# Expert sums: VectorE's addition of an older group's second slot stands in front of the newest group's dot products, not behind them

## The chip, the cores and the metric

The kernel runs on one core of a Trainium2 chip. The metric is the device time of the whole program in microseconds (us); lower is better. The engines are TensorE (PE), VectorE (DVE), ScalarE (ACT), GpSimd (POOL) and SyncE (SP). Each works through its own instructions in order, and they wait for one another by semaphores only.

## The reference, cut to what matters

Two layers of mixers over 512 latent tokens and 256 context tokens. Behind the mixers of each layer stands an expert layer (PEER): each token picks 128 experts (8 heads with 16 each) and adds up their value rows, each weighted by a gate and by the GELU of a dot product:

```python
def block(args):
    xb, eb, gb = args
    a = jax.nn.gelu(jnp.einsum('tkd,td->tk', u_tab[eb], xb), approximate=False)
    return jnp.einsum('tk,tkd->td', gb * a, v_tab[eb])
```

There are 16384 experts in a layer; an expert's `u` and `v` rows have 1024 fp32 numbers each.

## The kernel before

**Units and groups.** A unit is one tile of 128 tokens in one layer; there are ten, numbered u0 to u9. For each of its 128 experts GpSimd issues one indirect DMA, which fetches for each of the 128 tokens the `u` and the `v` row of one expert (128 x 2048 fp32, 1.05 MB) into a slot. Two slots make a group (`GS = 2`), so a unit has 64 groups and the program 640. The ring has 8 slots (`RS = 8`), that is 4 groups.

**What happens to group k.** VectorE waits for each slot's gather and forms the dot product of its `u` half with the tokens (two `tensor_tensor_reduce`, L2318; in the trace each is a CUSTOM_DVE_ANT_0 row and a small accumulator read). ScalarE then makes GELU, weights and a small diagonal matrix for each slot (L1694 to L1700) and signals `diag`. TensorE multiplies the `v` half by that matrix and so adds it to the unit's sum in PSUM (L930).

**Groups with a slot beside.** For 83 of the 640 groups (`BESIDE`) TensorE adds only the first slot. VectorE adds the second: XP = slot's `v` half x weight + XP (L2329, SCALAR_TENSOR_TENSOR; L2327 for the first such slot of a unit). It waits for `diag` of that group first and signals `beside` behind. These groups are the ones whose turn falls into stages that are heavy on TensorE: 9 in the projections of layer 0 for the latent tokens (`qkv`), 15 in `mlp`, 10 in `mc` and 21 in `merge` after it; in layer 1 three in `q`, 4 in `mc` and 21 in `merge` of the last pair of tiles.

**When a slot is free.** Before GpSimd gathers group k+4 it waits until group k has left the ring: `slots_free` from TensorE and, for these groups, `beside` from VectorE too:

```python
pool.wait_ge(s("slots_free"), (n - RS) // GS + 1)
if BESIDE[(n - RS) // GS]:
    pool.wait_ge(s("beside"), N_BESIDE[(n - RS) // GS])
```

**The order of the work.** The mixers are cut into stages and steps. `walk` goes over them on each engine and calls `group(i)` for i = 0, 1, 2, ... between the steps, at places that a table of quotas sets and that are the same on all engines. At place i VectorE forms the dot products of group i, ScalarE works on group i-1, TensorE on group i-2 (`LAG_PE = 2`), and VectorE's addition for a group beside is that of group i-2. At the end of each phase a barrier lets TensorE, ScalarE and VectorE wait for one another (`phase_end`, L1720 on VectorE); in `merge`, TensorE waits for VectorE's last mixing step (`mt_done`, L2180) before it goes on to the output projection. The weights of the stages (`in_w_in`, `in_w_mix`) come through a ring of three slots, loaded from SP's queue over the same 16 DMA engines as the gathers.

Of the kernel before, what the change touches and what calls it, by code (L numbers as in the profile page):

```python
# [9 lines left out]
D, SEQ, CTX, DEPTH, P = 1024, 512, 256, 2, 128  # L10
# [18 lines left out]
GROUPS = PH * TOPK // GS  # L29
LAG_ACT, LAG_PE, LAG_TAIL = 1, 2, 3  # L30
# [141 lines left out]
PSEQ = [item for _, items, _ in SEGMENTS for item in items]  # L172
# [50 lines left out]
def added_groups():  # L223

    flags = []
    for i, item in enumerate(PSEQ):
        if item is not None:
            flags.append(4 <= item[1] < GROUPS - 4 and STAGE_AT[i + LAG_PE] in ADDED_STAGES)
    return flags, list(itertools.accumulate(int(f) for f in flags))


BESIDE, N_BESIDE = added_groups()
# [44 lines left out]
def build(nc, io):  # L277
    fp32, u32 = mybir.dt.float32, mybir.dt.uint32
    ALU, ACT, AX = mybir.AluOpType, mybir.ActivationFunctionType, mybir.AxisListType
    es = ExitStack()  # L280
    with es:
# [6 lines left out]
        def sem(name):  # L288
            return es.enter_context(nc.semaphore(name))
# [3 lines left out]
        def s(name):  # L293
            if name not in S:
                S[name] = sem(name)
            return S[name]

        def view(base, shape, parts=P):
            n = int(np.prod(shape))
            ap = sbuf[0:parts, base:base + n]  # L300
            if len(shape) == 2:
                return ap.rearrange("p (a b) -> p a b", a=shape[0])
            if len(shape) == 3:
                return ap.rearrange("p (a b c) -> p a b c", a=shape[0], b=shape[1])
            return ap
# [6 lines left out]
        def keep(n):  # L312
            at[0] += n
            return at[0] - n
# [39 lines left out]
        XP = view(keep(D), [D])  # L354
        ACTS, GELU, WGT = (view(keep(16), [16]) for _ in range(3))
# [3 lines left out]
        RING = view(RING_AT, [RS, 2 * D])  # L359
# [93 lines left out]
        def slots(u, g):  # L453

            first = u * PH * TOPK + g * GS
            return [(n, n % RS, n % 16, (g * GS + i) // TOPK, (g * GS + i) % TOPK) for i, n in enumerate(range(first, first + GS))]
# [1250 lines left out]
        def _(dve):  # L1707
            V_ = nc.vector
            TT, TSC, STT = V_.tensor_tensor, V_.tensor_scalar, V_.scalar_tensor_tensor
            cnt = defaultdict(int)  # L1710

            def nxt(name, by=1):
                cnt[name] += by
                return cnt[name]
# [593 lines left out]
                yield  # L2308

            def group(i):  # L2310
                item = PSEQ[i]
                if item is not None:
                    u, g = item
                    if g == 0:
                        dve.wait_ge(s(f"xt_in{u % 2}"), 16 * (u // 2 + 1))
                    for n, sl, c, h, k in slots(u, g):
                        dve.wait_ge(gathered[sl], 16 * (n // RS + 1))
                        V_.tensor_tensor_reduce(out=RING[:, sl, 0:D], in0=RING[:, sl, 0:D], in1=XT[:, u % 2, :], scale=1.0, scalar=0.0,  # L2318
                                                op0=ALU.mult, op1=ALU.add, accum_out=ACTS[:, c:c + 1])
                    dve.drain().then_inc(s("dots"), 1)  # L2320
                late = PSEQ[i - LAG_PE] if i >= LAG_PE else None
                if late is not None and BESIDE[late[0] * GROUPS + late[1]]:
                    j = late[0] * GROUPS + late[1]
                    n, sl, c, h, k = slots(*late)[1]
                    dve.wait_ge(s("diag"), j + 1)
                    if not any(BESIDE[late[0] * GROUPS:j]):
                        TSC(XP, RING[:, sl, D:2 * D], WGT[:, c:c + 1], None, ALU.mult).then_inc(s("beside"), 1)  # L2327
                    else:
                        STT(XP, RING[:, sl, D:2 * D], WGT[:, c:c + 1], XP, ALU.mult, ALU.add).then_inc(s("beside"), 1)  # L2329
                tail = PSEQ[i - LAG_TAIL] if i >= LAG_TAIL else None  # L2330
                if tail is not None and tail[1] == GROUPS - 1:
                    u = tail[0]
                    dve.wait_ge(s("summed"), u + 1)
                    if UNITS[u][1] in (0, CT):
                        dve.wait_ge(s("g2_in"), nxt("g2_in", 64))
                    TT(XP, psum[:, 0:D], G2P, ALU.mult).then_inc(s("acc_out"), 1)
                    dve.drain()
                    dve.wait_ge(s("xp_in"), 64 * (u + 1))
                    TT(XT[:, u % 2, :], XT[:, u % 2, :], XP, ALU.add)
                    dve.drain().then_inc(s("added"), 1)  # L2340

            XS_IN = {}
            n = 0
            for stages, _, _ in SEGMENTS:
                for kind, l, pairs in stages:
                    n += 32 * len(NORM_AT.get((l, pairs), ())) if kind == "route" else 0
                    for p in pairs if kind in ("norm1", "merge") else ():
                        n += 32
                        XS_IN[l, p] = n
            walk(dict(norm1=norm1, qkv=qkv, kv=qkv, q=qkv, da=da, mlp=mlp, ml=ml, ml_back=ml, ml_on=ml, mc=mc, edge=edge, mln=mln, merge=merge, route=route, final=final), group)  # L2350


# [61 lines left out]
```

## Time and profile before

| | us |
|---|---|
| median of three runs (5303.41 to 5306.64) | 5304.95 |
| the profiled execution's own time | 5302.89 |
| its span, first to last instruction | 5301.1 |
| TensorE busy | 3919.9 (74%) |
| VectorE busy | 2878.4 (54%) |
| ScalarE busy | 1709.3 (32%) |
| GpSimd busy | 1457.7 (27%) |
| mean granted TensorE clock | 0.855 of full speed |
| moved by DMA | 1712.53 MB, 323 GB/s on average |

No engine is busy all the time: the shares are averages over stages with different limits, so the stretches in which groups with a slot beside fall are read one by one. Line numbers (L...) are those of the kernel before.

### The profile page before, as it was taken

Reading aid. Unit: us, or ns where it says so; the run is one execution under the profiler, and the core shown is the slowest. Engines: PE = TensorE matmul, PEld = TensorE weight load, DVE = VectorE, ACT = ScalarE, POOL = GpSimd, SP = SyncE. Lnnn points to the kernel's source line nnn. Section 1 sums busy time; section 2 is a strip of 40 time slices with the busy share of each in tenths; the row PEclk is TensorE's granted clock in tenths of the full one; section 3 lists DMA queues with packets and bytes.
Section 4 is the critical chain, followed back from the end, with each engine's and each line's share of the span. In section 5 each row is a group of like instructions: output and inputs, shape, how many; then the busy total and the mean of one; then the engine's idle time right before and its main releaser. Section 6 shows DMA issues by size and latency. Waiting matters only on the chain.

```text
span 5301.1 us, 61468 instructions
## 1 busy us (share of the span) xinstructions
PE 3919.9 (74%) x21152; PEld 2352.9 (44%) x21152; DVE 2878.4 (54%) x6732; ACT 1709.3 (32%) x4654; POOL 1457.7 (27%) x1295
## 2 busy tenths in 40 slices
PE   5998687889976886676576667897667997655555
PEld 3676554656743553333232335676234664211111
DVE  1313767666568446765455443334676457844454
ACT  1210237342533534333322322221235343322222
POOL 0000022222222333333343341000332233345453
PEclk8899899889988998787788788798788998777677
DMA  6346477778998999999999995125987999899998
GB/s 252 143 159 244 158 272 272 277 279 315 407 371 324 384 420 384 400 393 381 383 420 392 409 420 221 65 95 214 383 358 262 350 391 381 329 421 421 402 421 352
DMA packets 265337, 1712.53 MB, mean 323 GB/s; under 512 B 37600, under 2 KB 39232, under 8 KB 77632
## 3 DMA queue, kind: packets, MB, share of 16 engines
q0 software_dynamic: 184320, 1342.26, 63.1%
q1 hardware_dynamic: 80704, 366.33, 18.5%
q8 instruction: 167, 2.74, 0.2%
q14 instruction: 146, 1.20, 0.1%
HBM read 1690.46 MB, written 17.92 MB: 322 GB/s over the span
## 4 chain that ended last, share of the span: by engine, by line
PE 39%; DMA 27%; DVE 18%; ACT 5%; issue 4%; POOL 3%; DVEq 2%; ACTq 2%; SPq 0%; PEldq 0%; POOLq 0%; PEld 0%
PE psum L540 25%; DMA arena<-in_uv,arena 24%; PE psum L930 9%; DVE arena L2318 7%; POOL arena L1313 3%; DVE arena L2221 1%; DVE arena L2214 1%; PE psum L485 1%; DVE arena L2215 1%; DMA arena<-in_norm_g 1%; DMA arena<-in_w_ada 1%; ACT arena L1410 1%; PE psum L729 1%; PE psum L728 1%; PE psum L557 1%
## 5 line engine op out<-in xcount | busy, mean ns | idle before, releaser
L1313 POOL DMA_INDIRECT arena<-in_uv,arena x1280 | 1453.8, 1136 | 3806.1 <-PE psum L930 2204.7
L2318 DVE CUSTOM_DVE_ANT_0 arena<-arena 128x1024 f32<-128x1024 f32 x1280 | 1551.3, 1225 | 1202.2 <-DMA arena<-in_uv,arena 1142.7
L930 PE MATMUL psum<-arena 64*64 64x512 f32 x9576 | 1476.0, 743 | 913.7 <-ACTq L1701 824.1
L540 PE MATMUL psum<-arena 128*128 128x256 f32 (+2 forms) x8480 | 1971.0, 390 | 155.3 <-DVEq L1720 104.1
L540 PEld LDWEIGHTS psum<-arena 128*128 128x128 f32 (+1 forms) x8480 | 1625.0, 196 | 599.4 <-issue 182.4
L930 PEld LDWEIGHTS psum<-arena 64*64 64x64 f32 x9576 | 360.6, 156 | 1793.4 <-ACTq L1701 1155.4
L1694 ACT ACTIVATE arena<-arena 128x2 f32<-128x2 f32 x640 | 131.0, 205 | 1600.2 <-DVEq L2320 1585.3
L1700 ACT ACTIVATE arena<-arena 128x64 f32<-128x64 f32 x1197 | 356.2, 341 | 45.3 <-issue 1.0
L1697 ACT ACTIVATE arena<-arena 128x1 f32<-128x1 f32 x1280 | 307.4, 287 | 46.9 <-issue 3.1
L485 PE MATMUL psum<-arena 128*128 128x128 f32 (+1 forms) x680 | 117.1, 323 | 167.2 <-DVE arena L1781 45.3
L1694 ACT ACT_TABLE_LOAD x158 | 202.7, 1283 | 41.0 <-DVEq L2320 37.3
L485 PEld LDWEIGHTS psum<-arena 128*128 128x128 f32 (+1 forms) x680 | 91.0, 168 | 217.1 <-issue 64.2
L2329 DVE SCALAR_TENSOR_TENSOR arena<-arena 128x1024 f32<-128x1024 f32 x79 | 101.5, 1285 | 9.9 <-issue 0.5
L1593 ACT ACT_TABLE_LOAD x68 | 87.2, 1283 | 58.7 <-PE psum L540 49.8
L2318 DVE DVE_READ_ACCUMULATOR2_ANT arena<- 128x1 f32 x1280 | 105.6, 82 | 0.0
L628 PE MATMUL psum<-arena 64*128 64x256 f32 (+1 forms) x288 | 67.6, 588 | 37.9 <-ACT arena L1410 22.9
L2211 DVE MAX8 arena<-arena 128x8 f32<-128x128 f32 (+1 forms) x240 | 59.7, 290 | 65.8 <-ACT arena L1632 53.2
L1389 ACT ACTIVATE arena<-psum 128x256 f32<-128x256 f32 x68 | 26.1, 384 | 208.7 <-PE psum L540 208.6
L643 PE MATMUL psum<-arena 128*128 128x128 f32 x416 | 63.7, 306 | 36.2 <-ACT arena L1419 36.2
L1351 ACT ACTIVATE arena<-arena 128x1024 f32<-128x1024 f32 x22 | 23.2, 1055 | 208.2 <-DVEq L2193 193.5
L1752 DVE TENSOR_TENSOR arena<-psum,arena 2x384 f32<-2x384 f32 x32 | 17.7, 553 | 115.1 <-PE psum L557 88.1
L2014 DVE SCALAR_TENSOR_TENSOR arena<-psum,arena 128x128 f32<-128x128 f32 x80 | 22.6, 344 | 105.4 <-PE psum L729 105.1
(207 smaller groups left out, 2449.3 us busy)
## 6 DMA issues: line engine op xcount, KB each, us to landing
arena<-in_w_in SPq DMA_DIRECT2D x92, 1024.0 KB, 7.5
arena<-in_w_mix SPq DMA_DIRECT2D x88, 768.0 KB, 8.2
arena<-in_w_ada SPq DMA_DIRECT2D x32, 1536.0 KB, 11.0
arena<-in_w_wq SPq DMA_DIRECT2D x40, 1152.0 KB, 9.4
arena<-in_w_mix SPq DMA_DIRECT2D x24, 1024.0 KB, 5.4
arena<-in_w_wo SPq DMA_DIRECT2D x20, 1024.0 KB, 8.6
arena<-in_uv,arena POOLq DMA_INDIRECT x1280, 10.9
arena<-ada_rows SPq DMA_DIRECT2D x15, 512.0 KB, 5.6
```

The costliest lines, as they stand in the source:

```text
L485: return mm(out, in_, IDENT[0:n, 0:n], start=True, stop=True, is_transpose=True)
L540: ins = mm(out, a, b, start=(i == 0), stop=(i == last))
L628: ins = mm(psum[:, 1024 + m * 1024 + a:1024 + m * 1024 + b], qt[rows, h, i * P:(i + 1) * P], KT[rows, h, a:b], start=True, stop=True)
L643: ins = mm(psum[:, 3840:3840 + P], wt[:, kt * P:(kt + 1) * P], V[:, kt, h * P:(h + 1) * P], start=(kt == 0), stop=(kt == nk - 1))
L930: ins = mm(psum[o, r_ * 512:r_ * 512 + 512], DIAG[rows, c, :], RING[rows, sl, D + half * 512:D + (half + 1) * 512], start=first, stop=last ...
L1313: pool.indirect_dma_start(RING[:, sl, :], None, io["uv"], bass.IndirectOffsetOnAxis(IDX[:, t, h * TOPK + k:h * TOPK + k + 1], 0)).then_inc ...
L1593: A.activation(sig[:, n % 4, :], bank(b, PW), ACT.Sigmoid).then_inc(s("sig"), 1)
L1694: A.activation(GELU[:, c0:c0 + GS], ACTS[:, c0:c0 + GS], ACT.Gelu)
L1697: A.activation(WGT[:, c:c + 1], GELU[:, c:c + 1], ACT.Copy, scale=GATE[:, t, h * TOPK + k:h * TOPK + k + 1])
L1700: A.activation(DIAG[:, c, :], PAIR, ACT.Copy, scale=WGT[:, c:c + 1])
L2318: V_.tensor_tensor_reduce(out=RING[:, sl, 0:D], in0=RING[:, sl, 0:D], in1=XT[:, u % 2, :], scale=1.0, scalar=0.0, op0=ALU.mult, op1=ALU.ad ...
L2329: STT(XP, RING[:, sl, D:2 * D], WGT[:, c:c + 1], XP, ALU.mult, ALU.add).then_inc(s("beside"), 1)
```

## The change

In VectorE's `group(i)` the block that adds group i-2's second slot moves from behind the dot products of group i to in front of them. Nothing is added or removed, and the other engines' streams are the same.

```diff
             def group(i):
+                late = PSEQ[i - LAG_PE] if i >= LAG_PE else None
+                if late is not None and BESIDE[late[0] * GROUPS + late[1]]:
+                    j = late[0] * GROUPS + late[1]
+                    n, sl, c, h, k = slots(*late)[1]
+                    dve.wait_ge(s("diag"), j + 1)
+                    if not any(BESIDE[late[0] * GROUPS:j]):
+                        TSC(XP, RING[:, sl, D:2 * D], WGT[:, c:c + 1], None, ALU.mult).then_inc(s("beside"), 1)
+                    else:
+                        STT(XP, RING[:, sl, D:2 * D], WGT[:, c:c + 1], XP, ALU.mult, ALU.add).then_inc(s("beside"), 1)
                 item = PSEQ[i]
                 if item is not None:
...
                     dve.drain().then_inc(s("dots"), 1)
-                late = PSEQ[i - LAG_PE] if i >= LAG_PE else None
-                if late is not None and BESIDE[late[0] * GROUPS + late[1]]:
-                    j = late[0] * GROUPS + late[1]
-                    n, sl, c, h, k = slots(*late)[1]
-                    dve.wait_ge(s("diag"), j + 1)
-                    if not any(BESIDE[late[0] * GROUPS:j]):
-                        TSC(XP, RING[:, sl, D:2 * D], WGT[:, c:c + 1], None, ALU.mult).then_inc(s("beside"), 1)
-                    else:
-                        STT(XP, RING[:, sl, D:2 * D], WGT[:, c:c + 1], XP, ALU.mult, ALU.add).then_inc(s("beside"), 1)
                 tail = PSEQ[i - LAG_TAIL] if i >= LAG_TAIL else None
```

VectorE's row in the last steps of `qkv` (layer 0, latent tokens), before: ISA rows are dot products (the 128x1 ones read the accumulator), and `gathered0` to `gathered7` are the ring's slots.

```order
L2318 ISA arena<-arena 128x1024 [waits gathered4]
L2318 ISA arena 128x1
L2318 ISA arena<-arena 128x1024 [waits gathered5]
L2318 ISA arena 128x1
L2329 SCALAR_TENSOR_TENSOR arena<-arena 128x1024 [waits diag]
L2318 ISA arena<-arena 128x1024 [waits gathered6]
L2318 ISA arena 128x1
L2318 ISA arena<-arena 128x1024 [waits gathered7]
L2318 ISA arena 128x1
L2329 SCALAR_TENSOR_TENSOR arena<-arena 128x1024 [waits diag]
```

The same place on VectorE in the changed kernel, where the moved addition has line L2319 and the dot products L2327:

```order
L2319 SCALAR_TENSOR_TENSOR arena<-arena 128x1024 [waits diag]
L2327 ISA arena<-arena 128x1024 [waits gathered4]
L2327 ISA arena 128x1
L2327 ISA arena<-arena 128x1024 [waits gathered5]
L2327 ISA arena 128x1
L2319 SCALAR_TENSOR_TENSOR arena<-arena 128x1024 [waits diag]
L2327 ISA arena<-arena 128x1024 [waits gathered6]
L2327 ISA arena 128x1
L2327 ISA arena<-arena 128x1024 [waits gathered7]
L2327 ISA arena 128x1
```

Where no step's work stands between two groups, the addition for group i-2 has moved ahead by exactly one pair of dot products with its two waits for gathers.

VectorE's row in `merge` of layer 1's last pair, before; L2173 and L2176 are the step's own work, which waits for `sig` from ScalarE and reads and frees TensorE's results in PSUM:

```order
L2318 ISA arena<-arena 128x1024 [waits gathered0]
L2318 ISA arena 128x1
L2318 ISA arena<-arena 128x1024 [waits gathered1]
L2318 ISA arena 128x1
L2329 SCALAR_TENSOR_TENSOR arena<-arena 128x1024 [waits diag]
L2173 TENSOR_TENSOR arena<-arena,psum 128x256 [waits sig]
L2176 TENSOR_TENSOR arena<-arena 128x256
L2318 ISA arena<-arena 128x1024 [waits gathered2]
```

And in the changed kernel, at the same place:

```order
L2319 SCALAR_TENSOR_TENSOR arena<-arena 128x1024 [waits diag]
L2327 ISA arena<-arena 128x1024 [waits gathered0]
L2327 ISA arena 128x1
L2327 ISA arena<-arena 128x1024 [waits gathered1]
L2327 ISA arena 128x1
L2173 TENSOR_TENSOR arena<-arena,psum 128x256 [waits sig]
L2176 TENSOR_TENSOR arena<-arena 128x256
L2319 SCALAR_TENSOR_TENSOR arena<-arena 128x1024 [waits diag]
```

The step's own work comes straight behind the dot products now, and the addition stands between it and the next dot products.

## Rows read from the trace of the kernel before

**Rows 1.** GpSimd's waits, whole program: total us, times, longest us

```profile
POOL arena L1313 <- PE psum L930: 2204.7, 488, 117.1
POOL arena L1313 <- DVE arena L2329: 352.4, 67, 17.3
```

**Rows 2.** The page's groups: count | busy us, mean ns | idle before

```profile
L2318 DVE CUSTOM_DVE_ANT_0 arena<-arena 128x1024 f32<-128x1024 f32 x1280 | 1551.3, 1225 | 1202.2 <-DMA arena<-in_uv,arena 1142.7
L2329 DVE SCALAR_TENSOR_TENSOR arena<-arena 128x1024 f32<-128x1024 f32 x79 | 101.5, 1285 | 9.9 <-issue 0.5
```

**Rows 3.** Chain of waits, end of qkv: start us, us, what

```profile
744.03 1.23 DVE arena L2318
...
745.38 1.30 DVE arena L2329
...
747.44 0.94 POOL arena L1313
...
748.69 7.66 DMA arena<-in_uv,arena
...
756.37 1.23 DVE arena L2318
...
757.73 1.28 DVE arena L2329
```

**Rows 4.** Timeline, end of qkv: start us, us, engine, line [idle before]

```profile
733.59 1.09 PE L930 MATMUL psum<-arena 64*64 64x512 f32 x8 [0.90 <-ACTq L1701]
...
750.72 1.09 PE L930 MATMUL psum<-arena 64*64 64x512 f32 x8
...
752.53 0.59 ACT L1700 ACTIVATE arena<-arena 128x64 f32<-128x64 f32 x2
...
759.11 2.94 PE L628 MATMUL psum<-arena 64*128 64x512 f32 x8 [7.31 <-DVEq L1720]
```

**Rows 5.** Timeline, mlp of layer 0

```profile
942.10 1.99 PE L930 MATMUL psum<-arena 64*64 64x512 f32 x8 [5.58 <-ACTq L1701]
...
1028.99 0.59 ACT L1700 ACTIVATE arena<-arena 128x64 f32<-128x64 f32 x2
...
1033.59 0.79 PE L728 MATMUL psum<-arena 36*128 36x128 f32 x2 [9.15 <-DVEq L1720]
```

**Rows 6.** Timeline, end of merge in layer 0

```profile
1461.74 1.28 DVE L2329 SCALAR_TENSOR_TENSOR arena<-arena 128x1024 f32<-128x1024 f32 x1
...
1464.05 9.77 PE L540 MATMUL psum<-arena 128*128 128x256 f32 x32 [5.00 <-DVEq L2180]
```

**Rows 7.** TensorE's waits from 4160 to 4360 us, merge in layer 1

```profile
PE psum L930 <- ACTq L1701: 6.3, 5, 3.7
PE psum L540 <- DVEq L2180: 6.2, 1, 6.2
```

**Rows 8.** Timeline of TensorE in the same merge

```profile
4264.02 5.47 PE L540 MATMUL psum<-arena 128*128 128x256 f32 x24
4273.21 1.98 PE L930 MATMUL psum<-arena 64*64 64x512 f32 x8 [3.73 <-ACTq L1701]
4275.13 7.09 PE L540 MATMUL psum<-arena 128*128 128x256 f32 x24
```

**Rows 9.** Stretches: engines' busy us, granted clock, DMA share, GB/s

```profile
1300.00:1460.00 160.00, 154.34 (x759) 113.80 (x757) 91.24 (x142) 83.74 (x146) 44.07 (x41) 0.99 1.00 400
...
4200.00:4260.00 60.00, 60.00 (x299) 43.98 (x300) 35.94 (x57) 36.46 (x64) 17.76 (x16) 1.00 0.93 370
4260.00:4300.00 40.00, 36.27 (x169) 26.01 (x168) 22.07 (x34) 19.91 (x35) 9.86 (x10) 0.91 0.94 372
4300.00:4355.00 55.00, 46.30 (x217) 34.14 (x216) 33.53 (x52) 26.57 (x53) 14.64 (x14) 0.94 1.01 408
```

**Rows 10.** Timeline: a gather's issue beside a dot product

```profile
4248.76 1.23 DVE L2318 CUSTOM_DVE_ANT_0 arena<-arena 128x1024 f32<-128x1024 f32 x1 [0.38 <-DMA arena<-in_uv,arena]
4248.82 1.98 POOL L1313 DMA_INDIRECT arena<-in_uv,arena  x1 [5.52 <-DVE arena L2329]
```

## The prediction

> **What bounds the kernel now.** I read the page first: no engine is busy all the time, so a share decides nothing. What the moved instruction can change is when GpSimd may gather again, so GpSimd's waits come next. It waits mostly for TensorE, in ordinary groups; but 67 times, 352.4 us together and 5.3 us each, VectorE's addition for a group beside is what ends its wait [rows 1]. So in most of the 83 groups beside the slot comes free by that addition and not by TensorE. Then the two instructions: an addition takes 1.285 us, and VectorE hardly ever sat idle right before one (0.5 us in all), so `diag` had long been there; a dot product takes 1.225 us and VectorE waited 1142.7 us for their gathers in the whole program [rows 2]. An addition that needs nothing new stands behind a wait that is often long.
>
> The chain of waits at the end of `qkv` shows what this makes [rows 3]. Read it downwards: last dot product of a group (744.03), addition (745.38), 0.75 us until GpSimd may go, first gather issued (747.44), second gather (748.69, still 7.66 us from its issue to the landing), dot product (756.37), addition (757.73). The second addition belongs to two groups later. So a loop of 756.37 - 744.03 = 12.34 us carries two groups, 6.2 us each. This is a loop of latencies; what TensorE does plays no part in it.
>
> Whether the loop costs time I read from TensorE's idle time in the stretches with groups beside. In most of them TensorE runs through: from 4200 to 4260 us it is busy 60.00 of 60 us [rows 9]. It stands still at four kinds of place, and in each VectorE was late:
> - end of `qkv`: TensorE's last work is at 750.72, and it waits 7.31 us for VectorE's barrier [rows 4];
> - end of `mlp`, layer 0: 9.15 us [rows 5];
> - end of the mixing in `merge`, layer 0: 5.00 us, with an addition from 1461.74 right in front [rows 6];
> - `merge` of layer 1: 6.3 us in five waits for ScalarE, which had waited for dot products, and 6.2 us at its end [rows 7]. After the longest wait the next products took 1.98 and 7.09 us, where the same ones take 1.09 [rows 4] and 5.47 [rows 8]: 2.5 us more, at a mean granted clock of 0.91 in that stretch [rows 9].
>
> **The change, part by part.** No work is added or removed: the same 79 + 4 instructions with the same durations. Moved is the addition for group k: before, it ran behind the dot products of k+2; now it runs in front of them, that is behind those of k+1 and the step's own work. The loop of rows 3 then carries three groups, not two. Its length stays: 12.34 us at the end of `qkv`, so 12.34 / 3 = 4.1 us a group. VectorE's own work for a group is 2 x 1.2 + 1.3 = 3.7 us [rows 2] plus the step's. TensorE gives one group per step, 5.47 + 1.09 us, a little overlapped, some 6.4 us in `merge` [rows 4, 8], so TensorE or the DMA engines should bound these stretches and not the loop. No DMA changes its place in any queue; GpSimd's gathers start earlier, and those are what could meet the weight loads.
>
> Term 1, end of `qkv`. With gathers on time, ScalarE is last at the barrier: it ends at 752.53 + 0.59 = 753.1, say 753.3 for TensorE to start, against 759.11: 5.8 us [rows 4]. The 0.90 us wait at 733.59 was for a dot product that had waited for such a gather, and it should go too. Sum 6.7 us.
>
> Term 2, `mlp`. ScalarE's last work ends at 1028.99 + 0.59 = 1029.6, TensorE could start at 1029.9 and not 1033.59: 3.7 us [rows 5]. But here the change also costs. TensorE waits 5.58 us at 942.10 for the diagonal of a group whose dot products VectorE reached late, because VectorE was busy with gate rows, not because of a gather. The addition stands in front of these dot products now, so they end 1.3 us later and TensorE with them. That leaves 2.4 us. I take 3.0, since gathers on time should also let ScalarE's last work come a little earlier (bounds 2.4 and 4.5).
>
> Term 3, `merge` of layer 0. The DMA share from 1300 to 1460 us is 1.00 at 400 GB/s, and TensorE is busy 154.34 of 160 us [rows 9]. Nothing is to be had inside. Of the 5.00 us at the end the addition's own 1.3 us go in any case, since it stands no longer between the last gather and the mixing step; the rest only if the gathers land earlier, for which the ring has room in the stage before. I take 3.0 (bounds 1.3 and 5).
>
> Term 4, `merge` of layer 1. TensorE's side offers 6.3 + 2.5 + 6.2 = 15 us, less some 2 us that its last step needs: 13. The DMA side offers less: shares 0.93, 0.94 and 1.01 over 60, 40 and 55 us make 0.96 [rows 9], so of the 150 us of this stretch 4% are free, 6 us. The nearest row to this case is the other `merge`, which runs at 1.00 and 400 GB/s. I take 5 (bounds 1.3 and 13).
> The Trainium skill puts the ceiling higher (DMA: Bandwidth & Descriptors, Where 436 GB/s comes from: 435 GB/s by the SBUF ports). By that page 370 GB/s would be 85% of the ceiling, term 4 would be TensorE's 13 us, and my time 8 us lower. The trace disagrees where weight loads and gathers run together: share 1.00 at 400.
>
> Elsewhere nothing: the groups in `mc`, `q` and at unit borders run at TensorE's or ScalarE's pace, and at a place where neither gathers nor `diag` are late, two instructions that change places end at the same time. In the few places where `diag` of group i-2 comes late, the wait is no longer covered by dot products; VectorE's 0.5 us of idle time [rows 2] says how rare this is while it runs at today's pace.
>
> The sum: 6.7 + 3.0 + 3.0 + 5.0 = 17.7 us. The profiled execution took 5302.89 us (span 5301.1), 2.1 us under the median; 5302.9 - 17.7 + 2.1 = 5287.3. What is won is kept, since the ring holds four groups and the weight ring three loads: all later work follows the same table and moves up with it. I predict **5287 us**.
>
> **The rivals.**
> - *The DMA engines give nothing.* For it: share 1.00 in one `merge`, 1.01 in the last third of the other [rows 9]. More gathers in flight then only delay one another and the `in_w_mix` loads, for which TensorE waits. Against: the first two thirds of the other `merge` have 6 to 7% free, and terms 1 and 2 don't rest on either. Terms 3 and 4 shrink to the additions' own 1.3 us each: 6.7 + 3.0 + 2.6 = 12.3, and with 2 to 5 us lost to late weights 5293 to 5298.
> - *The slot does not come free much sooner, or the issue gets slower.* VectorE would have to be held elsewhere, by `diag` or TensorE's `slots_free`; or the gather's issue, which now always starts together with a dot product, takes 1.98 us as at 4248.82 [rows 10] and not 0.94 [rows 3]. Two such issues add 2 us to a loop, 14.4 us for three groups, 4.8 each, still under TensorE's 6.4. So it costs time only where gathers are last: about half of 17.7 is left at worst, 5296, down to no change if the slots are held by TensorE. The Trainium skill (GPSIMD Engine Reference, Key points) speaks for it: GpSimd shares its SBUF interfaces with VectorE and contends with instructions that have two SBUF inputs, as both of these have. The trace agrees, with the 1.98 us.
> - *Slower.* Each dot product pair starts 1.3 us later wherever VectorE is not waiting for a gather, and ScalarE's diagonal and TensorE's multiplication follow. The row for it is the 5.58 us wait at 942.10. It decides if TensorE has no slack for it in more than 17.7 / 1.3 = 14 of the 83 groups. For 30 groups: 39 us lost, 17.7 won, 5326. Against it: from 4160 to 4360 us, with 21 groups beside, TensorE waits for ScalarE only five times [rows 7]; in the other steps it comes after the diagonal is there.
>
> **How the numbers follow.** Forecast 0.62, full DMA 0.17, no sooner or slower issue 0.11, slower 0.10. A measurement here tells about 0.2% (10.6 us) from no change, that is 5294.3. The forecast lies below it; of the full-DMA case 0.05 does and 0.12 does not; the third case is within; so faster 0.67, same 0.23, slower 0.10. The lower bounds of the terms add up to 6.7 + 2.4 + 1.3 + 1.3 = 11.7, the upper ones to 6.7 + 4.5 + 5 + 13 = 29.2, and 2 to 4 us may come from a clock that no longer falls behind shorter gaps: 5272 to 5293. The range reaches up to 5302 to take in the second and third case.
>
> **What the changed profile would show.** VectorE's addition still without idle time before it; GpSimd's waits that end with an addition down from 352 us to under half, with more ended by TensorE; the wait of 7.31 us at the end of `qkv` down to 1 or 2 us; the 9.15 us down to about 5; the five waits in layer 1's `merge` nearly gone; the wait at 942 grown to about 6.9 us; the DMA share in both `merge` stages at 1.00. I am wrong if the additions now wait for `diag`, if TensorE waits for `in_w_mix` for more than the few us of today, or if its waits for ScalarE grow at many places.

## The result, and the profile after

The changed kernel takes 5263.1 us (median of six runs, 5256.6 to 5273.0) against 5305.8 us (six runs of the kernel before): ratio 0.9921, 95% interval 0.9911 to 0.9932, or 42 us faster. The forecast was 5287 us in a range of 5272 to 5302: right in sign, less than half of the size, and outside the range.

The page of the kernel after: busy time of each engine, then two groups with their count, busy us, mean ns and idle time before. The addition is L2319 now, the dot product L2327.

```profile
span 5256.1 us, 61468 instructions
...
PE 3896.5 (74%) x21152; PEld 2338.6 (44%) x21152; DVE 2874.2 (55%) x6732; ACT 1709.1 (33%) x4654; POOL 1463.5 (28%) x1295
...
L1313 POOL DMA_INDIRECT arena<-in_uv,arena x1280 | 1459.6, 1140 | 3758.1 <-PE psum L930 2177.2
...
L2319 DVE SCALAR_TENSOR_TENSOR arena<-arena 128x1024 f32<-128x1024 f32 x79 | 101.6, 1286 | 22.6 <-ACTq L1701 13.4
```

The work is the same and takes the same time. The additions now wait 13.4 us for `diag` in total, in four waits; that is the price. (The 9.9 us of idle time in [rows 2] are nearly all pauses of about 0.12 us, one before each addition; the only longer one was the 0.5 us that the prediction read.)

GpSimd's waits in the kernel after:

```profile
POOL arena L1313 <- PE psum L930: 2177.2, 483, 117.2
...
POOL arena L1313 <- DVE arena L2319: 330.7, 64, 14.9
```

These hardly moved from [rows 1], although everything that hangs on them did. GpSimd issues as many gathers as before at nearly the same pace, so its waits shift in time and keep their length. The sum of an engine's waits doesn't show whether what it issues comes sooner.

TensorE does show it. Four places of its timeline after, which answer to [rows 4], [rows 5] and [rows 6]:

```profile
751.90 1.57 PE L628 MATMUL psum<-arena 64*128 64x512 f32 x8 [1.60 <-DVEq L1720]
758.91 2.94 PE L628 MATMUL psum<-arena 64*128 64x512 f32 x8 [5.44 <-ACT arena L1410]
...
931.33 1.98 PE L930 MATMUL psum<-arena 64*64 64x512 f32 x8 [5.57 <-ACTq L1701]
...
1018.91 0.79 PE L728 MATMUL psum<-arena 36*128 36x128 f32 x2 [5.28 <-ACTq L1327]
...
1437.27 7.20 PE L540 MATMUL psum<-arena 128*128 128x256 f32 x32 [0.56 <-DVEq L2180]
```

The wait at the end of `qkv` went from 7.31 to 1.60 us, the one at the end of `mlp` from 9.15 to 5.28 us, ended by ScalarE's barrier now, and the one at the end of the mixing in layer 0 from 5.00 to 0.56 us; there the 32 products behind it take 7.20 us and not 9.77.

TensorE's waits from 4130 to 4330 us, `merge` of layer 1, which answer to [rows 7]:

```profile
PE psum L540 <- DVEq L2180: 4.9, 1, 4.9
PE psum L540 <- DMA arena<-in_w_mix: 2.9, 1, 2.9
...
PE psum L930 <- ACTq L1701: 0.6, 1, 0.6
```

The five waits of 6.3 us have become one of 0.6 us. The two `merge` stages as stretches (length, busy us of PE, PEld, DVE, ACT and POOL, granted clock, DMA share, GB/s), first before and then after:

```profile
1306.00:1464.00 158.00, 151.84 (x744) 112.63 (x744) 90.36 (x140) 85.01 (x151) 43.62 (x41) 0.99 1.00 403
4172.00:4349.00 177.00, 160.74 (x777) 116.16 (x778) 94.75 (x150) 92.45 (x164) 47.25 (x45) 0.96 0.96 381
```

```profile
1286.00:1438.00 152.00, 151.44 (x746) 112.38 (x745) 89.85 (x141) 84.25 (x149) 43.87 (x40) 0.99 1.01 413
4140.00:4305.00 165.00, 156.30 (x776) 113.63 (x776) 94.98 (x149) 91.63 (x162) 51.00 (x46) 0.99 0.99 405
```

Layer 0's stage went from 403 to 413 GB/s at practically the same share, and TensorE runs through it: 151.44 of 152 us. These rows carry most of what the prediction got wrong.

The chain of waits in `merge` of layer 1, before, shows what held this stage. It starts with an addition and runs over gathers (the second and third row are the issue and the landing):

```profile
4208.87 1.30 DVE arena L2329
...
4210.93 0.94 POOL arena L1313
...
4212.17 10.96 DMA arena<-in_uv,arena
...
4224.51 1.30 DVE arena L2329
...
4238.97 1.30 DVE arena L2329
...
4254.49 1.30 DVE arena L2329
...
4272.03 1.30 DVE arena L2329
```

From addition to addition it is 14.5 to 17.5 us for two groups, on average 7.9 us a group, while TensorE needs 6.4. So the loop that the prediction read at the end of `qkv` bound this stage too. After the change the same view has TensorE alone for about 80 us, 6.42 us a step:

```profile
4184.84 1.02 PE psum L930 x8
4185.86 5.40 PE psum L540 x24
```

Only in the last 40 us of the stage do gathers appear again, now in a loop of three groups:

```profile
4280.07 1.23 DVE arena L2327
...
4282.49 1.30 DVE arena L2319
...
4286.20 16.97 DMA arena<-in_uv,arena
...
4303.19 1.23 DVE arena L2327
```

**A ruler for the stages.** ScalarE's GELU (L1694) runs once for each of the 640 groups in every kernel. The time between the starts of two of them measures a stretch in all kernels alike. In us, from the profiled executions:

| kernel | up to attention (u0 g0 to g16) | mlp, layer 0 (u0 g32 to g48) | ml behind it (u0 g48 to g60) | merge, layer 0 (u1 g12 to g40) | merge, layer 1 (u7 g0 to g36) |
|---|---|---|---|---|---|
| before | 131.6 | 145.7 | 103.7 | 232.2 | 299.7 |
| after | 121.5 | 142.0 | 97.9 | 223.1 | 286.3 |
| front_qkv | 124.5 | 145.8 | 94.7 | 234.1 | 299.8 |
| front_mlp | 131.6 | 142.0 | 101.3 | 237.4 | 296.7 |
| front_merge0 | 131.9 | 146.2 | 93.3 | 226.1 | 296.4 |
| front_merge1 | 131.8 | 146.2 | 93.4 | 234.9 | 286.4 |
| front_last | 131.6 | 145.1 | 98.1 | 234.2 | 300.9 |
| release_late | 135.4 | 155.5 | 97.9 | 247.7 | 309.3 |
| light_mix | 132.0 | 148.1 | 98.0 | 227.9 | 289.5 |
| busy_pe | 135.1 | 149.4 | 93.4 | 241.3 | 300.4 |
| busy_short | 130.5 | 146.3 | 94.7 | 239.2 | 296.3 |
| lag1_behind | 121.0 | 142.5 | 97.0 | 224.5 | 285.1 |
| lag1_front | 121.1 | 142.9 | 97.6 | 222.4 | 283.4 |
| merge_lag1 | 124.7 | 142.0 | 97.9 | 222.3 | 283.4 |

### The profile page after: what moved, and what is told of

Read it like the earlier page. It is cut to its first block, busy times and chain, and to the rows that moved or that the text cites. A ratio compares the mean times of both kernels' runs of the same rounds, so it can differ in the third digit from the quotient of the medians.

```text
span 5256.1 us, 61468 instructions
## 1 busy us (share of the span) xinstructions
PE 3896.5 (74%) x21152; PEld 2338.6 (44%) x21152; DVE 2874.2 (55%) x6732; ACT 1709.1 (33%) x4654; POOL 1463.5 (28%) x1295
## 4 chain that ended last, share of the span: by engine, by line
PE 42%; DMA 23%; DVE 17%; ACT 6%; issue 4%; POOL 3%; DVEq 3%; ACTq 2%; SPq 0%; PEldq 0%; POOLq 0%; PEld 0%
PE psum L540 28%; DMA arena<-in_uv,arena 20%; PE psum L930 9%; DVE arena L2327 6%; POOL arena L1313 3%; DVE arena L2221 1%; DVE arena L2214 1%; DVE arena L2215 1%; PE psum L485 1%; ACT arena L1410 1%; DMA arena<-in_norm_g 1%; DMA arena<-in_w_ada 1%; ACT arena L1700 1%; DVE arena L2287 1%; PE psum L728 1%
## 5 line engine op out<-in xcount | busy, mean ns | idle before, releaser
L1313 POOL DMA_INDIRECT arena<-in_uv,arena x1280 | 1459.6, 1140 | 3758.1 <-PE psum L930 2177.2
L2327 DVE CUSTOM_DVE_ANT_0 arena<-arena 128x1024 f32<-128x1024 f32 x1280 | 1548.4, 1225 | 1095.9 <-DMA arena<-in_uv,arena 1041.5
L540 PE MATMUL psum<-arena 128*128 128x256 f32 (+2 forms) x8480 | 1963.1, 389 | 148.1 <-DVEq L1720 102.5
L1694 ACT ACTIVATE arena<-arena 128x2 f32<-128x2 f32 x640 | 130.9, 205 | 1555.6 <-DVEq L2329 1540.3
L2319 DVE SCALAR_TENSOR_TENSOR arena<-arena 128x1024 f32<-128x1024 f32 x79 | 101.6, 1286 | 22.6 <-ACTq L1701 13.4
L2327 DVE DVE_READ_ACCUMULATOR2_ANT arena<- 128x1 f32 x1280 | 105.9, 83 | 0.0
L2173 DVE TENSOR_TENSOR arena<-arena,psum 128x256 f32<-128x256 f32 x72 | 30.3, 422 | 130.1 <-ACT arena L1593 127.2
```

The lines of the kernel that those rows point to most:

```text
L540: ins = mm(out, a, b, start=(i == 0), stop=(i == last))
L1313: pool.indirect_dma_start(RING[:, sl, :], None, io["uv"], bass.IndirectOffsetOnAxis(IDX[:, t, h * TOPK + k:h * TOPK + k + 1], 0)).then_inc ...
L1694: A.activation(GELU[:, c0:c0 + GS], ACTS[:, c0:c0 + GS], ACT.Gelu)
```

## Experiments

Three theories stand for the gain. **A**: the slot comes free sooner, so three groups share a loop and not two. **B**: the addition is merely out of the way between the last gather and the barrier or mixing step. **C**: shorter gaps keep TensorE's clock up. A fourth, **D**, is for its size: in the `merge` stages the DMA engines are full, and little can be won.

### One stage at a time

Four kernels put the addition in front in one stage only; the stage is all that differs between them:

```diff
+                early = STAGE_AT[i] == ("qkv", 0, (1, 2))
+                if early:
+                    add(LAG_PE)
                 item = PSEQ[i]
...
                     dve.drain().then_inc(s("dots"), 1)
+                if not early:
+                    add(LAG_PE)
```

front_qkv: 

> The addition stands in front only in the qkv stage of layer 0 (9 of 83 groups), behind everywhere else. Theory A (the slot comes free sooner, a loop carries three groups): TensorE's 7.31 us wait at the end of qkv falls to about 1.6 us, and the attention stage behind it gives 3 to 4 us more because TensorE's clock does not fall; by 10 us, and time 5295. Theory B (only the tail counts: the addition no longer lies between the last gather and the barrier): 1.3 us. Theory C (the gain behind the gap is the clock's): the first scores product of 64x512 takes 1.57 us, not 2.94.

Measured: 5296.5 us, ratio 0.9983 (0.9973 to 0.9992). TensorE's rows at the end of `qkv`:

```profile
756.07 2.94 PE L628 MATMUL psum<-arena 64*128 64x512 f32 x8 [2.73 <-DVEq L1720]
764.45 2.94 PE L628 MATMUL psum<-arena 64*128 64x512 f32 x8 [5.44 <-ACT arena L1410]
```

Its ruler is 7.1 us shorter than before. Here the gap was 2.73 us and not 1.60, and the first product took 2.94 us; the change itself had 1.57 us there and 3 us more of gain. So A holds against B's 1.3 us, though neither the expected wait of 1.6 us nor the 10 us were reached, and C's 1.57 us did not come; what is won behind the gap varies between executions.

front_mlp: 

> In front only in the mlp stage of layer 0 (15 groups). Theory A: the 9.15 us wait falls to about 5.3 us, ended by ScalarE; 4 us, and up to 6 us more in the ml stage behind it if the clock stays up or rises sooner. Theory B: 1.3 us. The recorded prediction's loss of 1.3 us at the wait of 5.58 us would show as 6.9 us there; if ScalarE's own work ended that wait, it stays at 5.6 us.

Measured: 5300.7 us, ratio 0.9991 (0.9981 to 1.0). The rows at both disputed waits:

```profile
942.62 1.99 PE L930 MATMUL psum<-arena 64*64 64x512 f32 x8 [5.56 <-ACTq L1701]
...
1030.21 0.79 PE L728 MATMUL psum<-arena 36*128 36x128 f32 x2 [5.29 <-ACTq L1327]
```

5.56 us: the loss of 1.3 us did not come. The trace of the kernel before says why; ScalarE's timeline ahead of that diagonal:

```profile
937.13 0.63 ACT L1461 ACTIVATE arena<-arena 36x512 f32<-36x512 f32 x1 [6.13 <-DVEq L1974]
...
939.14 0.39 ACT L1474 ACTIVATE arena<-psum 128x256 f32<-128x256 f32 x1 [0.16 <-issue]
939.55 1.28 ACT L1694 ACT_TABLE_LOAD   x1
940.84 0.21 ACT L1694 ACTIVATE arena<-arena 128x2 f32<-128x2 f32 x1
```

ScalarE was still at its gate rows and then loaded a table until 940.8. In the kernel before the dot products ended at 939.6, which left just about the 1.3 us that the addition takes. It fits in front, while ScalarE loads its table. The `ml` stage behind took 101.3 us, within the 93.3 to 103.7 us of kernels that are alike there, so the expected "up to 6 us more" can't be told.

front_merge0: 

> In front only in merge of layer 0 (21 groups), where the DMA share was 1.00. Theory A: the wait of 5.00 us at the end falls under 1 us, and the 9.77 us of products behind it to 7.20; 7 us, and GB/s over the stage rise from 403 to about 412. Theory D (DMA engines full, as one rival of the prediction had it): 1.3 to 3 us and GB/s as before.

front_merge1: 

> In front only in merge of layer 1 (21 groups). Theory A: TensorE's five waits for ScalarE fall from 6.3 us to under 1 us, GB/s over the stage rise from 381 to 405, and the stage is 11 to 13 us shorter. Theory D: at most 5 to 6 us, since the DMA share was 0.96. The four partial kernels together should give the 42 us of the whole change, if nothing is shared between the stages.

Measured: front_merge0 5289.5 us, ratio 0.9975 (0.9964 to 0.9985); front_merge1 5292.1 us, ratio 0.9982 (0.9972 to 0.9993). The same stretches as above, first in front_merge0, then in front_merge1:

```profile
1306.00:1464.00 158.00, 155.99 (x778) 115.81 (x780) 94.21 (x150) 86.28 (x156) 46.70 (x42) 1.00 1.01 414
4172.00:4349.00 177.00, 162.80 (x792) 116.93 (x790) 100.24 (x158) 90.23 (x164) 48.95 (x46) 0.95 0.97 388
```

```profile
1306.00:1464.00 158.00, 151.01 (x738) 112.67 (x735) 94.47 (x146) 85.39 (x156) 44.66 (x40) 0.98 1.00 403
4172.00:4349.00 177.00, 168.55 (x827) 122.78 (x824) 104.83 (x166) 93.58 (x174) 55.12 (x50) 0.96 1.00 409
```

Each stage with the change runs at 414 or 409 GB/s, and the other one, without it, at 388 or 403. Theory D's numbers are refuted in both by the rates and by the ruler (226.1 and 286.4 us against means of 235.7 and 298.6 without the change); the ratio of front_merge1 alone, 4 to 15 us, would not exclude its 5 to 6 us. The four ratios add up to 0.69% (37 us), and the whole change is 0.79% with an interval of 0.68 to 0.89: the stages add up, within the error.

### The same order with a later release

`release_late` has the changed order on VectorE, but GpSimd also waits for the next group's addition where there is one:

```diff
-                                pool.wait_ge(s("beside"), N_BESIDE[(n - RS) // GS])
+                                k_ = (n - RS) // GS
+                                pool.wait_ge(s("beside"), N_BESIDE[k_ + 1] if BESIDE[k_ + 1] else N_BESIDE[k_])
```

> The changed order on VectorE everywhere, but where group k+1 is beside too, GpSimd waits for that group's addition as well before it gathers group k+4. So the addition is out of the way as in the change, and the slot is released about when the kernel before released it: the loop carries two groups again. Theory A (sooner release makes the gain): most of the 42 us is gone, time within 12 us of 5305. Theory B (order alone): the gain stays, 5263.

Measured: 5344.7 us against 5307.1, ratio 1.0062 (1.0047 to 1.0076). All of the gain is gone and by the ratio 33 us more, so A's "within 12 us of 5305" was missed too. The release is not where the kernel before had it: it waits for the step's own work as well, as the chain in `merge` of layer 1 shows (dot product, step's work, addition, and the next dot product of the loop; the landing of 12.26 us lies between the last two):

```profile
4254.00 1.23 DVE arena L2331
...
4255.35 0.42 DVE arena L2174
...
4256.48 1.30 DVE arena L2321
...
4272.06 1.23 DVE arena L2331
```

That is 18.1 us for two groups, and 15.8 in the next turn. The two stretches:

```profile
1306.00:1464.00 158.00, 145.36 (x690) 107.32 (x689) 84.90 (x134) 72.21 (x131) 43.51 (x39) 0.96 0.93 364
4172.00:4349.00 177.00, 153.40 (x745) 106.92 (x745) 86.48 (x138) 75.75 (x145) 41.29 (x39) 0.93 0.91 347
```

With VectorE's order as in the change, the instant of release alone moves the program by 75 to 82 us (by the ratios, and from 5263 to 5345). As the loop is longer here than before, the run doesn't say by itself that the order gives nothing; `lag1_behind` below does.

### The addition in front only at the end of a stage

`front_last` has `early = i in (14, 47, 78, 99, 436, 453, 482)`, the last place in each stage, with a drain between two additions that now touch.

> The kernel before, with the addition in front only at the last of its places in each of the seven stages (7 of 83). Theory B (the addition out of the way of the barrier or of the last mixing step is the gain): most of the 42 us. Theory A: up to 1.3 us at each of the four stages that end with VectorE late, at most 5 us; time 5300 to 5306.

Measured: 5311.2 us, ratio 1.0006 (0.9995 to 1.0018). No gain, and its stretches lie within 0.6 us of the range of the kernels that are alike there. B falls for the ends of the stages.

### Busy instead of idle

Both kernels are the one before, with products whose results nobody reads:

```diff
+                for _ in range(count):
+                    mm(bank(b, PW), IDENT, ht[:, 0, :], start=True, stop=True)
```

busy_pe: 

> The kernel before with products on TensorE that nobody reads in the waits for the barrier: 28 at the end of qkv (6.2 us at full clock) and 36 at the end of mlp (8 us) in layer 0. The gaps stay, but TensorE is not idle in them. Theory C (behind these two gaps the change won 3.6 and about 5.5 us by TensorE's clock alone): time 5296, the clock after both gaps at its upper level and the first 64x512 products at 1.57 us. If the stages behind won because of something else (gathers that were there sooner), no change, 5305.

Measured: 5309.8 us, ratio 1.0005 (0.9994 to 1.0016), and inconclusive: 28 products took 12.37 us, not 6.2, and made the gaps longer. An fp32 product of this size is two rows of 0.22 us in the trace, and I had priced it by one.

busy_short: 

> The kernel before with unread products that fit into the waits, one of them being 0.44 us and not 0.22 us as the earlier run of this kind assumed: 14 at the end of qkv (6.2 us), 18 at the end of mlp (8 us), 9 at the end of merge in layer 0 (4 us). The gaps keep their ends. Theory C: behind qkv the second 64x512 product follows the first after 7.0 us and not 8.4, and the stretch up to the attention stage is 1.4 to 3.6 us shorter; behind the mixing of layer 0 the products take 7.20 us and not 9.77; in all 4 to 6 us of clock, 5300. If the clock had no part in the change: 5305.

Measured: 5298.2 us, ratio 0.9986 (0.9974 to 0.9998). At the end of `qkv`:

```profile
759.76 1.57 PE L638 MATMUL psum<-arena 64*128 64x512 f32 x8 [2.69 <-DVEq L1734]
766.77 2.94 PE L638 MATMUL psum<-arena 64*128 64x512 f32 x8 [5.44 <-ACT arena L1424]
```

The first product takes 1.57 us and the second follows after 7.01 us, where [rows 4]'s product took 2.94 us and the next came 8.4 us later. The ruler is 1.2 us shorter. So the clock gives 1.2 to 1.4 us there. In `merge` of layer 0 the 32 products behind the wait took 8.88 us, against 9.77 before and the expected 7.20, and the stage was no shorter (239.2 us). The median agrees with C's 5300, but of its 5 us (interval 1 to 14) the profiled stretches show little more than these 1.2 to 1.4; where the rest comes from is open.

### Half of the mixing weights

`light_mix` is the kernel before with half of the bytes in the `in_w_mix` loads of both stages:

```diff
+                    if name == "mix" and (l == 1 or state.setdefault("light", 0) < 24):
+                        state["light"] = state.get("light", 0) + 1
+                        src, dst = src[:, 0:768], dst[:, 0:768]
```

> The kernel before, but the 24 in_w_mix loads of each of the two merge stages fetch only half of the columns (0.39 MB instead of 0.79 MB, 9.4 MB less in each stage; the other half of each slot keeps old values, so this part of the computation is left out). Theory D (the DMA engines bound these stages before): they reach TensorE's pace, about as in the change: merge of layer 0 from about 235 us to 224, merge of layer 1 from about 299 to 286, time 5282. Theory A (the two-group loop bounded them): the loop's gathers land a little sooner as there is less beside them, and each stage gains some 2 to 5 us; time 5297 to 5300.

Measured: 5285.0 us, ratio 0.996 (0.9943 to 0.9977). The stages take 227.9 and 289.5 us: 8 and 9 us of the 11 and 12 that the change wins, which is nearer to D's numbers than to A's. Stretches of 160 and 130 us inside them:

```profile
1300.00:1460.00 160.00, 156.33 (x759) 116.33 (x758) 93.34 (x147) 82.13 (x144) 40.67 (x42) 0.98 0.92 350
...
4200.00:4330.00 130.00, 129.09 (x645) 93.83 (x643) 81.33 (x125) 76.41 (x135) 40.19 (x38) 1.00 0.94 360
```

So traffic did play a part before. The chain says how: from 4217 to 4290 us it still runs over additions and gathers, but a turn of two groups takes 14.0 to 14.7 us here, 7.1 a group, and not 7.9. Less traffic beside the gathers shortens the loop; the loop stays the bound. D in its strict form (no more than the old rate can be moved) is what the two `front_merge` runs exclude. And the share is 0.92 and 0.94 here at 350 and 360 GB/s, where the kernel after moves 413 and 405 at 1.01 and 0.99: it rises by a tenth while the rate rises by almost a fifth.

### Sooner still

`lag1_behind` adds group i-1's slot behind the dot products of group i, `lag1_front` in front of them:

```diff
+                add(1)
```

lag1_behind: 

> The addition for group i-1 stands right behind the dot products of group i, ahead of the next step's own work; in the change that same addition comes behind this work, in front of the dot products of i+1. Theory A: slots come free up to 1 to 3 us sooner where a step's work lay between; three groups in the loop as in the change. Since TensorE already runs through in most of these stretches after the change: 5263, and at most 5 us less. Against it: diag of group i-1 may not be there, as ScalarE has only just had its turn; then VectorE waits and all is up to 5 us slower than the change.

lag1_front: 

> The addition for group i-1 stands in front of the dot products of group i: the loop would carry four groups, but VectorE must wait for diag of i-1, which ScalarE finishes 1.5 to 3 us after the dot products of i-1. Theory: VectorE's wait for ScalarE at each of 83 groups, some hidden by gathers that are not there yet; 5265 to 5290, slower than the change. If VectorE has slack for it everywhere, as fast as the change or a few us faster.

Measured: 5265.6 us, ratio 0.9925 (0.9911 to 0.994), and 5276.0 us, ratio 0.9938 (0.9925 to 0.9952).

The first is more than a variant. In `lag1_behind` the addition stands behind the dot products and ahead of the step's own work, the very place that it has in the kernel before; only its group is one younger, so that three groups share the loop. The whole gain is there, in all four stages of the ruler. So the sooner release makes the gain, and the order as such (theory B, at any place of a stage) nothing that can be measured.

GpSimd's waits in lag1_front, and VectorE's additions:

```profile
POOL arena L1313 <- PE psum L930: 2499.2, 547, 117.1
...
POOL arena L1313 <- DVE arena L2320: 29.3, 5, 12.1
```

```profile
L2320 DVE SCALAR_TENSOR_TENSOR arena<-arena 128x1024 f32<-128x1024 f32 x79 | 101.7, 1287 | 134.1 <-ACTq L1701 131.4 <-issue 2.0
```

Now TensorE releases nearly every slot, and nothing more is to be had from the addition, while VectorE waits 131.4 us for diagonals. The `merge` stages gain 1 and 3 us by it, the attention stage loses 6 (u0 g16 to g32: 129.4 us against 123.4).

`merge_lag1` therefore takes the shorter lag only in the two `merge` stages and the changed order elsewhere:

```diff
+                lag = 1 if STAGE_AT[i] in (("merge", 0, (1,)), ("merge", 1, (2,))) else LAG_PE
+                while added[0] <= i - lag:
+                    late = PSEQ[added[0]]
+                    added[0] += 1
```

> The change, and in the two merge stages the addition for group i-1, not i-2, in front of the dot products of group i. In the kernel with that everywhere, these two stages took 222.4 and 283.4 us, against 223.1 and 286.3 in the changed kernel, while attention behind qkv lost 6 us. So 3 us less than the change: 5260, if diag is there in time.

Measured: 5264.7 us, ratio 0.9923 (0.9905 to 0.9941). The two stages took 222.3 and 283.4 us as planned, but the program isn't measurably faster than the change (0.9921). The change stays the best version of these.

## Why the prediction was right in its mechanism and wrong in size

- **The mechanism was right, the bound of the `merge` stages was not.** The prediction said that the addition stood behind a wait that it didn't need, that the loop of [rows 3] carried two groups and would carry three, and that TensorE would then bound the stretches. release_late and lag1_behind show that the release makes the gain, and front_last that the place before a barrier doesn't. But it took the DMA engines for what leaves little to win in `merge`, and did not read the loop there.
- **Term 1, 6.7 us, measured 9.** The five kernels with a sooner release in `qkv` have a mean of 122.5 us up to attention, the five with the old order and nothing added there 131.8. The gap gave 5.7 us as worked out. The term left out the clock behind it, of which busy_short shows 1.2 to 1.4 us, and the third product, which follows sooner by a varying time.
- **Term 2, 3.0 us, measured 4.** The new bound is ScalarE's last work, as forecast: 5.28 us remain. The price of 1.3 us charged against it was wrong: the wait at 942.10 was put down to VectorE's late dot products, but ScalarE's own table load ended just as late.
- **Terms 3 and 4, 3.0 and 5.0 us, measured 11 and 12.** Here the size failed. The stages without the change average 235.7 and 298.6 us (six and seven kernels, 232.2 to 241.3 and 296.3 to 300.9), with it 224.6 and 286.4 (two each).
- **The step that failed** is, for term 4, "The DMA side offers less ... 4% are free, 6 us": a share near 1.00 was read as a limit, and TensorE's 13 us were cut to 5 by it. 12 came: TensorE's waits for ScalarE fell by 5.7 us, the wait at the end by 1.3, that for `in_w_mix` by 0.5, and TensorE's busy time by 4.4 us at a granted clock of 0.99 and not 0.96. The bound before was the loop, 7.9 us a group, and the trace of the kernel before showed it; the prediction had measured the loop only at the end of `qkv`, where it took 12.34 us and not 15.8. That TensorE was busy 60.00 of 60 us from 4200 us on [rows 9] hid it: TensorE still had work in hand, and stood still only from 4269 us.
- **For term 3** the same step, "Nothing is to be had inside", was nearly true of the one profile that it was read from: of the 9.1 us between the two profiles 7.0 lie at the end of the mixing, 4.4 in the wait (5.00 to 0.56) and 2.6 in the products behind it (9.77 to 7.20), which the sum had left to the range. Inside, TensorE stood for 1.2 us only. But other executions with the old order took up to 241.3 us, and in front_last the chain from 1340 to 1420 us is the gather loop, 15.5 us for two groups.
- **The other bound** stood in the prediction's text, from the Trainium skill (DMA: Bandwidth & Descriptors, Where 436 GB/s comes from): a ceiling of 435 GB/s, by which term 4 would be 13 us. The same section of the Trainium skill also says that between HBM and SBUF the HBM side binds at about 358 GB/s. The measurement lies below the first figure and above the second: 400 before, 413 after. The words "the trace disagrees" were wrong, since the trace then showed only what was asked of the engines. The Trainium skill (Perfetto Trace Analysis, Identifying the Most-Contended Engine) also says to judge DMA by the memory bandwidth used, because with 16 engines their busy share misleads; the forecast overlooked it, and the runs agree: light_mix moved 350 GB/s at a share of 0.92, the kernel after 413 at 1.01.
- **"Its length stays" was wrong.** In the `merge` stages the median time from a gather's issue to its landing grew from 8.4 and 9.1 us to 12.2 and 13.6 us, with more gathers in flight. For most of both stages that does no harm, as TensorE sets the pace there. In the last 40 us of layer 1's stage it does: the rows above have 23.1 us from dot product to dot product for three groups, 7.7 us a group against TensorE's 6.4, and 4.9 us of wait are left at the end. From 4180 to 4300 us the kernel after moves 417 and 419 GB/s; no slice of the program moves more than 421, so little is left to win there.
- **The signs.** Right: TensorE's waits at the end of `qkv` and `mlp`, the five waits in layer 1, and that `in_w_mix` would not become a wait. Wrong: GpSimd's waits for the addition (330.7 us, not under half of 352.4), the wait at 942 (5.57 us, not 6.9), and the additions "still without idle time": they wait 13.4 us for `diag`, which the prediction had named as a sign of being wrong and which cost nothing that the stages show.
- **The rivals.** Full DMA engines before the change: refuted. Slower issue beside dot products: a gather's issue takes 1140 ns on average after and 1136 before, so it didn't count. In both traces about half of the issues lie beside a dot product (643 and 632 of 1280, 1.32 us on average); "now always" was wrong. The 5293 us in the full-DMA case should be 5295 (5305 less 12.3, and 2 us lost). Slower by late dot products: the additions wait 13.4 us for diagonals, and no stage lost.

The four stages add up to 9 + 4 + 11 + 12 = 36 us on the ruler, the lower end of the interval of the ratio (36 to 47 us). Some 6 us up to the 42 I can't place. Part of the difference between the two profiles is certainly not the change's: the `ml` stage is 5.8 us shorter in the profile after, but among the four kernels that have nothing changed up to its end (before, front_merge0, front_merge1, light_mix) it took from 93.3 to 103.7 us, and the profile of the kernel before happens to be the slowest of all.

## What to carry to other kernels

Where an instruction both ends a buffer's life and stands behind a wait for a new buffer, count how many buffers share one loop, and read its length in every stage and not in one; moving the release in front of the wait adds one, here at the price of 13.4 us of VectorE's idle time. A DMA share near 1.00 is no proof of a limit when the gathers are issued in answer to their own completion: compare the GB/s with the highest that the same trace shows anywhere, here 421 in the page's row for the kernel before:

```profile
GB/s 252 143 159 244 158 272 272 277 279 315 407 371 324 384 420 384 400 393 381 383 420 392 409 420 221 65 95 214 383 358 262 350 391 381 329 421 421 402 421 352
```

And before a single profiled pair is read, measure each stretch in kernels that don't differ there.

## What was not expected of the hardware

- The share of busy DMA engines was 0.92 at 350 GB/s, 1.00 at 403 and 1.01 at 413 in the same stage (`merge` of layer 0), the first with half of each weight load left out.
- The `ml` stage took from 93.3 to 103.7 us with the same code up to its end. In the slowest execution the granted clock from 1034 to 1154 us was 0.81 on average, in the kernel after 0.86 from 1019.5 to 1134. What sets it is open.
- An fp32 product of 128x256 is two rows in the trace: 28 of them are 56 rows and take 12.37 us.
